# Softmax and weights-times-values of sixteen heads: another order of issue on TensorE, and one of four scalings moved to GpSimd

**Profiler page.** The page is one execution under the profiler, slowest core; times in us unless marked ns, Lnnn a source line. Parts: engine busy times, 40 slices in busy tenths (PEclk is TensorE's granted clock), DMA queues, the critical chain, the costliest instruction groups (busy, mean ns, idle before and its releaser), DMA issues.

```text
span 1985.0 us, 35099 instructions
## 1 busy us (share of the span) xinstructions
PE 1953.0 (98%) x14489; PEld 1928.4 (97%) x14489; DVE 1495.6 (75%) x2150; ACT 962.9 (49%) x1507; POOL 58.6 (3%) x80
## 2 busy tenths in 40 slices
PE   6999999999999999999999999999999999999998
PEld 6999999999999999999999999999988999999998
DVE  7869669678889688588797884895476796875974
ACT  7536335337756345245554452453265663552542
POOL 0000000002200000000000000000010000000000
PEclk9999999999999999999999999999999999999999
DMA  3322222322222223223212322233200122232221
GB/s 140 110 80 107 86 86 86 107 75 80 81 88 85 83 88 110 92 87 107 75 69 86 107 86 86 89 115 107 84 22 1 65 102 90 87 107 69 102 96 59
DMA packets 55152, 172.70 MB, mean 87 GB/s; under 512 B 6320, under 2 KB 12752, under 8 KB 54976
## 3 DMA queue, kind: packets, MB, share of 16 engines
q1 hardware_dynamic: 52624, 165.50, 24.2%
q0 software_dynamic: 784, 3.04, 0.4%
q10 hardware_dynamic: 1584, 1.90, 0.3%
HBM read 167.72 MB, written 3.69 MB: 86 GB/s over the span
## 4 chain that ended last, share of the span: by engine, by line
PE 89%; DVE 6%; ACT 2%; issue 2%; ACTq 0%; POOL 0%; POOLq 0%; DVEq 0%
PE ps L591 45%; PE ps L564 39%; DVE gw L1430 1%; PE ps L825 1%; PE ps L850 1%; PE ps L932 1%; PE ps L835 1%; DVE raw L1460 1%; DVE rstd L1681 1%; DVE gw_f L1764 0%; PE ps L690 0%; DVE w_lo L1430 0%; DVE raw L1467 0%; ACT xs_hi L1150 0%; ACT w_hi L986 0%
## 5 line engine op out<-in xcount | busy, mean ns | idle before, releaser
L591 PE MATMUL ps<-xs_hi,gw 128*128 128x288 f32 x4928 | 995.5, 296 | 19.0 <-DVE gw L1430 15.8
L591 PEld LDWEIGHTS ps<-xs_hi,gw 128*128 128x128 f32 x4928 | 794.9, 188 | 22.4 <-DVE gw L1430 17.1
L591 PE MATMUL ps<-xs_lo,gw 128*128 128x288 f32 x2464 | 727.8, 295 | 0.0
L591 PEld LDWEIGHTS ps<-xs_lo,gw 128*128 128x128 f32 x2464 | 463.4, 188 | 0.3
L1430 DVE TENSOR_TENSOR gw<-raw,gw 128x1024 fp32r<-128x1024 f32 (+1 forms) x352 | 382.3, 1089 | 51.5 <-ACT gw L1008 31.6
L564 PE MATMUL ps<-act_hi,w_hi 128*128 128x288 f32 x1648 | 352.8, 296 | 0.9 <-DVE w_lo L1430 0.7
L564 PE MATMUL ps<-act_lo,w_hi 128*128 128x288 f32 x1648 | 352.7, 296 | 0.0
L564 PE MATMUL ps<-act_hi,w_lo 128*128 128x288 f32 x1648 | 352.6, 296 | 0.0
L986 ACT ACTIVATE w_hi<-raw 128x1024 fp32r<-128x1024 f32 (+1 forms) x140 | 141.2, 1009 | 379.5 <-PE ps L564 375.8
L564 PEld LDWEIGHTS ps<-act_hi,w_hi 128*128 128x128 f32 x1648 | 265.4, 189 | 1.3 <-issue 1.3
L564 PEld LDWEIGHTS ps<-act_lo,w_hi 128*128 128x128 f32 x1648 | 265.5, 189 | 0.0
(11 more groups left out here) (210 smaller groups left out, 1987.0 us busy)
## 6 DMA issues: line engine op xcount, KB each, us to landing
raw<-w_gu SPq DMA_DIRECT2D x176, 512.0 KB, 4.1
raw<-w_dn SPq DMA_DIRECT2D x32, 512.0 KB, 3.6
raw<-w_dn SPq DMA_DIRECT2D x32, 384.0 KB, 3.2
raw<-w_dn SPq DMA_DIRECT2D x32, 320.0 KB, 3.0
raw<-w_rec SPq DMA_DIRECT2D x20, 512.0 KB, 3.3
raw<-w_dn SPq DMA_DIRECT2D x32, 192.0 KB, 3.1
raw<-w_out SPq DMA_DIRECT2D x8, 512.0 KB, 3.3
raw<-w_q SPq DMA_DIRECT2D x8, 512.0 KB, 3.3
```

The source lines that it names most:

```text
L591: ins = nc.tensor.matmul(ps[:, bank, 0:HT], gv(wt, w)[:, 0, p * P:(p + 1) * P], xb(xt, p, b)[:, 0, :], start=start and i == n == 0, stop=s ...
```

**Starting point.**

- three executions: 1984.27, 1984.51, 1985.84 us (median 1984.51)
- span of the profiled execution: 1985.0 us
- TensorE busy over the span: 1953.0 us, 98%
- VectorE, ScalarE, GpSimd busy: 1495.6, 962.9, 58.6 us
- TensorE busy, 1460 to 1480 and 1480 to 1500 us: 20.00 and 20.00 us
- VectorE busy in the same stretches: 17.09 and 17.05 us
- ScalarE busy in the same stretches: 14.50 and 15.56 us

**Reference program.**

```python
s = jnp.einsum('bnqkgd,bnskd->bnkgqs', qg, k) * (HEAD_DIM ** -0.5)
s = jnp.where(valid, s + bias, NEG)            # bias: -slope(head) * distance
m = jnp.maximum(jnp.max(s, axis=-1, keepdims=True), sink)
p = jnp.exp(s - m)
p = p / (jnp.sum(p, axis=-1, keepdims=True) + jnp.exp(sink - m))
o = jnp.einsum('bnkgqs,bnskd->bnqkgd', p, v)
```

**Change tried.** TensorE takes heads in pairs: both heads' products with the values are issued in turn, tile by tile, after the second head's weights have been turned and copied; scores and turns are reordered around this. GpSimd, and not VectorE, scales the first 128x128 block of each head's weights, and the tile made from it is turned last. VectorE's loop over `maximum` and `normalise` is left in its order.

```diff
-                    for t in range(7):
+                    for t in (1, 2, 3, 4, 5, 6, 0):
+                        if t == 0:
+                            pe.wait_ge(first_ready, h + 1)
                         ins = nc.tensor.transpose(...)
...
-                def values(h):
+                def values(m):
...
+                    pe.wait_ge(pt_ready, 2 * m + 2)
...
                     for b in range(NBLK):
                         for t in ([0] if b == 0 else [2 * b - 1, 2 * b]):
                             kb = b if t == 2 * b else b - 1
+                            for i in range(2):
+                                ins = nc.tensor.matmul(ps[64 * i:64 * i + 64, 2 + m % 2, b * P:(b + 1) * P],
+                                                       v_tok[:, kb, 64 * g:64 * g + 64],
+                                                       pt[i][:, t * P:(t + 1) * P],
+                                                       start=t in (0, 2 * b - 1), stop=t == 2 * b)
...
-                for h in range(N_HEADS + 1):
-                    if h + 2 < N_HEADS:
-                        scores(h + 2)
-                    if 0 < h < N_HEADS:
-                        turn(h)
-                    if h == N_HEADS - 1:
-                        sample_scores(0)
-                    if h >= 1:
-                        values(h - 1)
+                for m in range(N_HEADS // 2):
+                    if m > 0:
+                        turn(2 * m)
+                    if 2 * m + 2 < N_HEADS:
+                        scores(2 * m + 2)
+                    turn(2 * m + 1)
+                    if 2 * m + 3 < N_HEADS:
+                        scores(2 * m + 3)
+                    else:
+                        sample_scores(0)
+                    values(m)
...
             def normalise(h):
                 o = 4 * (h % 2)
                 dve.wait_ge(exp_made, h + 1)
+                if h >= 2:
+                    dve.wait_ge(first_ready, h - 1)
...
-                for b in range(NBLK):
-                    t = slice(256 * b + (0 if b else P), 256 * (b + 1))
+                for b in range(1, NBLK):
+                    t = slice(256 * b, 256 * (b + 1))
...
+            def first_block(h):
+                pool.wait_ge(den_inverted, h + 1)
+                first = prob[h % 2][:, P:2 * P]
+                nc.gpsimd.tensor_scalar(first, first, inv_den[:, 4 * (h % 2):4 * (h % 2) + 1], None,
+                                        ALU.mult).then_inc(first_ready, 1)
...
             for h in range(N_HEADS):
...
+                if h >= 1:
+                    first_block(h - 1)
+            first_block(N_HEADS - 1)
```

More of the change, by code:

```diff
@@ L341, in build @@
         prob_ready = sem("prob_ready")
+        den_inverted = sem("den_inverted")
+        first_ready = sem("first_ready")
         prob_turned = sem("prob_turned")
@@ L837, in turn @@
                     ins.then_inc(prob_turned, 1)
-                def values(h):
-                    m, p, g = h // 2, 64 * (h % 2), h // 8
-                    pe.wait_ge(pt_ready, h + 1)
-                    if h == 0:
+                def values(m):
+                    g = m // 4
+                    pe.wait_ge(pt_ready, 2 * m + 2)
+                    if m == 0:
                         pe.wait_ge(dve_evac, evac(base["q"] + KD - 1))
-                    if h % 2 == 0 and m >= 2:
+                    if m >= 2:
                         pe.wait_ge(att_ready, m - 1)
@@ L849, in values @@
                             kb = b if t == 2 * b else b - 1
[L850 to L854, removed]
+                            for i in range(2):
[3 more added lines that the diff above has]
+                                                       start=t in (0, 2 * b - 1), stop=t == 2 * b)
+                                if t == 2 * (NBLK - 1):
+                                    ins.then_inc(pv_done, 1)
                 j0 = base["q"]
@@ L1948, in normalise @@
                 dve.wait_ge(exp_made, h + 1)
+                if h >= 2:
+                    dve.wait_ge(first_ready, h - 1)
                 own(nc.vector.tensor_tensor(inv_den[:, o:o + 4], row_sum[:, o:o + 4], sink_exp[:, o:o + 4], ALU.add))
-                own(nc.vector.reciprocal(inv_den[:, o:o + 4], inv_den[:, o:o + 4]))
-                for b in range(NBLK):
-                    t = slice(256 * b + (0 if b else P), 256 * (b + 1))
+                nc.vector.reciprocal(inv_den[:, o:o + 4], inv_den[:, o:o + 4]).then_inc(den_inverted, 1)
+                dve.wait_ge(den_inverted, h + 1)
+                for b in range(1, NBLK):
+                    t = slice(256 * b, 256 * (b + 1))
                     ins = nc.vector.tensor_scalar(prob[h % 2][:, t], prob[h % 2][:, t],
```

**Estimate beforehand.** TensorE was taken to bound attention before the change, about 4.3 us per head, with no wait on VectorE. Six waits (20 us) and the lower clock (12 us, less slack) made 28 us: 2012 us, range 1999 to 2027.

**Effect.** Slower: a run takes 1.7% more time than it did.

The changed kernel took 2018.01 us (median of four executions, 2015.7 to 2020.78) against 1984.45 us (four executions). The ratio is 1.0169, with a 95% interval of 1.0154 to 1.0183: 33.5 us slower.

What follows compares the result with a forecast made beforehand.

Steps and rivals of the forecast that it cites:

- What covered VectorE before: Attention before the change: VectorE's 3.4 us chain is hidden, as a turn and a product stand between scores(h + 1) and turn(h).
- Six waits of 3.3 us, 20 us in all: Odd turns of heads 3 to 13: each waits about 3.3 us for maxima and scaling, 20 us in sum.
- The clock, 12 us less some slack: TensorE after the waits: 3.4 us at half speed lose 1.7 us, 12 us in seven pairs; slack hides a little.
- Nothing is won by pairing the products: Even turns: if alternating column halves run side by side, products shrink and a wait fills the room; no gain.
- GpSimd's scaling takes about 0.2 us off VectorE's chain: Scaling before a turn: one of four scalings moves to GpSimd, saving about 0.2 us; a semaphore more gives part back.
- The sum, 28 us: Whole kernel: the odd turns' waits of 20 us and the clock's loss, less slack, together 28 us, about 2012 us.
- The strongest way to the other side: Eight pairs: products overlap fully, 3.34 to 1.7 us, VectorE's chain not in the way; 13 us go, 1971 us; faster 0.05.

**Why the prediction was right, and what it mis-sized.**

The main cause of the measured 33.5 us is the new order of issue on TensorE. It makes the scores of head 2m + 2 directly before it turns the weights of head 2m + 1, while VectorE still takes the maxima of those scores before it scales the weights for that turn. TensorE so waits 3.27 us in each of six pairs of heads for maxima and scaling, and these waits bring its clock down. With the scores issued one turn earlier, and all else of the change kept, the kernel took 1995.8 us in place of 2018.0. With the waits filled by useless products it took 2008.4 us at full clock in all but the first pair. In the two traces, of 34.4 us of loss the low clock accounts for some 16 us and the waits at full clock, less what the paired products save, for the other 18.5 us. The forecast of 2012 us (range 1999 to 2027) had both causes; its sum came near with the clock's share put at half of what it was.

- **What covered VectorE before.** The prediction says that VectorE's 3.4 us were hidden since a turn and a product stood between the scores and the turn that needs the scaling. These are only 2.6 us; the next scores stood there too, 4.3 us in all. The conclusion, no wait before, is right all the same.
- **Six waits of 3.3 us, 20 us in all.** Forecast from VectorE's 3.4 us per head, less the block that GpSimd took over. The trace of the changed kernel has six of 3.27 us, 19.6 us. Right.
- **The clock, 12 us less some slack, counted as 8 us in the sum of 28.** Forecast from one case of the trace before, where an idle 1.25 us was followed by some 4 us at 0.50 to 0.65, and so 3.4 us at half speed in each pair. In the changed kernel the clock was 0.50 for 6.5 us of one pair, and 0.74 on average over attention. Part of that is hidden: at full clock the even turns would wait some 1.6 us for VectorE after shorter products. With useless products in the waits the clock was 1.00 from the second pair on, and the kernel took 2008.4 us, 9.6 us less. Its trace gains 9.4 us between the turns of heads 3 and 13 and 6.5 us behind them, and loses 4.1 us in the first pair, which there ran at the low clock. So in the changed kernel's trace the clock cost about 16 us. Right in mechanism, too small in size; that the 1.7 us per pair came near the 1.9 us of the middle pairs is in part luck, for the time at half clock was about twice what was assumed, and some 40% of what it cost was hidden. The Trainium skill, in TensorE: Matmul & The Clock Gate, section What's actually happening, says that the array's clock is throttled by default and activity lifts it to 2.4 GHz. By that the trace agrees: filling the waits kept it up.
- **Nothing is won by pairing the products.** The forecast was that a wait for VectorE takes whatever room they leave. At full clock that holds: with the waits filled by useless products, 1.6 us of these stood behind the paired products, and the next turn began 0.06 us after VectorE's scaling. But it missed that at half clock two heads' products in turn take as long (3.3 us) as one after the other at full clock: they fit under VectorE's chain only because they are paired. With the products issued head by head the kernel took 2029.4 us, 11.4 us more.
- **GpSimd's scaling takes about 0.2 us off VectorE's chain, and a semaphore gives part of it back.** VectorE's scaling went from 1.29 to 1.02 us, and its whole chain from 3.4 to 3.2 us; the step from the reciprocal to the scaling, where the semaphore was added, went from 0.21 to 0.22 us. With GpSimd's part alone the kernel took 1984.4 against 1984.7 us: no difference, as TensorE bounds the kernel in that order.
- **The sum, 28 us.** It was 5.5 us short: 2012 us forecast, 2018.0 measured. The mis-sized term is the clock's, and most of all its share at the end, where only one pair's 1.7 us was counted: behind the turn of head 13 the changed kernel took 22.7 us at a granted clock of 0.62, and with useless products in the waits before it 16.2 us at 1.00, near the 15.2 us of before. The rest of the trace's 34.4 us, 18.5 us, is the pace of VectorE, 20 us forecast; it is read against a kernel that itself ran some 4 us of its first stretch at the low clock. The changed kernel has more short waits than the six (2.08 us before the first pair's products, 1.19 us before the last odd turn, three of 0.17 to 0.48 us before even turns), but the kernel before had waits of 0.30, 1.25 and 0.73 us there too, and they were not tested one by one.
- **The strongest way to the other side** was that the paired products overlap fully and VectorE's chain is not in the way, 1971 us. The first half came true: 28 instructions took 1.7 us where 14 had taken 1.67 us. The second half did not.

What stays open: with the scores one turn earlier the kernel is still 11 us above the one before. Its trace has a period of 10.2 us where two heads took 8.6 us before: waits of 0.64 and 1.07 us in each pair, and paired products at half clock, 3.1 us. Five such periods are 8 us of the 11, but no run filled these waits or took them away. Nor did any run change VectorE's order: that scaling this head before taking the next head's maxima would also have ended the long waits is not shown.

**What to carry to other kernels.**

When steps of a pipeline over several engines are reordered on one engine, write down for each step how much work of that engine stands between the result it hands over and the result it takes back; that must cover the other engine's chain, here 3.2 us. An engine whose order is left alone (maxima of the next head, then scaling of this one) can turn the new order into a ring. A wait on TensorE can cost twice, as here: once as a wait, and once more in the lower clock of the work behind it (18.5 and some 16 us). So a saving of TensorE's time that ends in a wait may be no saving at all.

**What the runs showed of the hardware.**

- TensorE's clock was low behind short waits too. With waits of 0.64 and 1.07 us in a pair of 10.2 us, the granted clock was 0.83 from 1470 to 1500 us, where it was 1.00 in the kernel before, without waits. Yet one wait of 1.25 us at the start of attention left it at 1.00 with GpSimd's part alone, where the trace before fell to 0.50 behind a wait of the same 1.25 us: a single wait of this length does not settle it.
- Useless work in a wait can make a kernel faster: 114 products more (6 times 12 and 7 times 6) and 9.6 us less.
- GpSimd took 0.81 us for 128x128 numbers, times one number per partition, and 0.85 us for 128x256, times a constant, in the same kind of instruction; its spans in the profile are rough. VectorE did three blocks of 128x256 in 1.02 us.
